# A hybrid mLSTM block on eight cores: head 0's steps one place later, another buffer rotation, and the norm diagonal on ScalarE

## The diff under test

Head 0's turn goes from behind head 1's first k part to behind its second, the outer product from behind the third k part to behind q, the outputs and the norm from behind q to behind o. Head 1's rows are broadcast behind the load of head 2's o tile instead of its q tile. The first two value tiles and the gate tile rotate over four raw buffers instead of two and then three, and the second value tile's rest is formed by VectorE. Head 0's weighted values are formed behind k_t, q_t. The last weighing and sum of the modulation tiles go behind a rounding or split of the first merge-gate tiles. The diagonal for the second norm is scaled by ScalarE in two operations. The rests of tiles a0 and a1 of the up projection are formed earlier.

```diff
-STEPS = {0: {}, 1: {("k", 0): ("turn -1",), ("k", 2): ("outer -1",), ("q", 0): ("out0 -1", "out1 -1", "norm -1")},
+STEPS = {0: {}, 1: {("k", 1): ("turn -1",), ("q", 0): ("outer -1",), ("o", 0): ("out0 -1", "out1 -1", "norm -1")},
          2: {("k", 0): ("turn_h -2",), **EVEN}}
...
 BROADCAST[TILE["k", 2]] = 0
+BROADCAST[TILE["o", 2]] = BROADCAST.pop(TILE["q", 2])
...
             elif n < TILE["mgm", KT - 1]:
-                b = n % RAW if w < 2 else (w - 2) % (RAW - 1)
+                b = n % RAW if w < 3 else w % (RAW - 1)
...
     if TILE["v", 0] <= n < TILE["mgm", 3]:      # by_pool
-        return True
+        return n != TILE["v", 0] + 1
...
# ScalarE
-            for i in sum_at(WEIGHED_AT, "k", H, 0):
-                weigh_tile(i)
             for j in range(KT):
                 n, e = TILE["mgm", j], ENTRY["mgm", j]
                 if j == KT - 1:
                     branch_hi(H - 1)
                 hi_split(n + AHEAD)
+                if j == 0:
+                    weigh_tile(SUMS - 1)
...
             hi_split(TILE["g", 0])
+            act.wait_ge(r2_ready, 1)
+            for b in range(NB):
+                ins = nc.scalar.mul(diag[:, b, :], ident[:, :], mean2[:, 1, b:b + 1])
+            ins.then_inc(diag_ready, 1)
...
# VectorE
                 if (kind, g) == ("o", 0):
                     gate_columns()
-                    weighted_values(0)
...
                     chain.step(vec.tensor_scalar(og[:, g % 2, :], og[:, g % 2, :], 1.0, None, ALU.add))
+                    if g == 0:
+                        weighted_values(0)
...
-            for i in sum_at(SUMMED_EARLY, "k", H, 0) + sum_at(SUMMED_LATE, "k", H, 1):
-                sum_tile(i)
+            sum_tile(SUMS - 2)
             for j in range(KT):
...
                 lo_split(TILE["mgm", j] + AHEAD)
+                if j == 1:
+                    sum_tile(SUMS - 1)
...
             for j in range(KT):
                 if TILE["wo", j] + AHEAD < TILE["a", 0]:
                     lo_split(TILE["wo", j] + AHEAD)
+                if j == KT - 1:
+                    lo_split(TILE["a", 1])
...
-            dve.wait_ge(r2_ready, 1)
-            vec.tensor_tensor(diag[:, :, :], ident[:, :].unsqueeze(1).broadcast_to([P, NB, P]),
-                              mean2[:, 1, :].unsqueeze(2).broadcast_to([P, NB, P]), ALU.mult).then_inc(diag_ready, 1)
-            lo_split(TILE["a", 1])
...
# GpSimd
-            for n in range(TILE["wm", 0] + AHEAD, TILE["a", 0]):
+            for n in range(TILE["wm", 0] + AHEAD, TILE["a", 0] + 1):
                 lo_split(n)
             pool.wait_ge(mean_ready, 1)
             gp.tensor_tensor(mean2[:, 1, :], mean2[:, 0, :], power[:, 0:NB], ALU.pow).then_inc(r2_ready, 1)
-            for name in ("a", 0), ("g", 0):
-                lo_split(TILE[name])
+            lo_split(TILE["g", 0])
```

## What the kernel has to compute

```python
p = hx @ w_in                                   # hx = rmsnorm(x) * (1 + scale) + shift
q, k = silu(conv3(p[q, k columns]));  v, gates, o = p[...]
h = mlstm_forward(q, k, v, gates) + mlstm_backward(q, k, v, gates)    # 8 heads x 128, context first
a = (rmsnorm_per_head(h) * mnorm_g * sigmoid(o)) @ w_m_out
b = (sb * conv3(sc * sx)) @ w_c_out             # short convolution branch
x = x + gate * ((sigmoid(gm) * a + sigmoid(gc) * b) @ w_o)
u = (rmsnorm(x) * (1 + scale2) + shift2) @ w_up # channel mixing
x = x + gate2 * ((gelu(conv3x3(u_a)) * u_g) @ w_down)
out = rmsnorm(x) * final_g
```

## The kernel as it stood

| | before |
|---|---|
| time, 3 runs | 793.9 us median (792.83 to 794.79) |
| profiled execution | 794.27 us, span 792.7 us on core 1 |
| spans of the 8 cores | 783.9 to 792.7 us |
| mean granted TensorE clock | 0.960 to 0.968 of full speed |
| TensorE busy | 732.6 us (92%) |
| VectorE busy | 525.9 us (66%) |
| ScalarE busy | 425.3 us (54%) |
| GpSimd busy | 364.4 us (46%) |
| TensorE's share of the chain that ended last | 57% |
| HBM traffic | 155 GB/s over the span |

### One profiled run, no edit

One profiled execution on the slowest core, in us unless ns is written; L12 is line 12 of the kernel. 1 busy time (PEld: TensorE's weight loads), 2 busy tenths in 40 slices (PEclk: granted clock), 3 DMA queues, 4 the chain that ended last, 5 costly groups with the idle time before them and its releaser, 6 DMA issues.

```text
span 792.7 us, 17119 instructions; the slowest of 8 cores (783.9 to 792.7 us)
## 1 busy us (share of the span) xinstructions
PE 732.6 (92%) x5434; PEld 694.6 (88%) x5434; DVE 525.9 (66%) x1044; ACT 425.3 (54%) x903; POOL 364.4 (46%) x363
## 2 busy tenths in 40 slices
PE   4788999998996999999999999998997969999995
PEld 3687999998985989989999989988997859999994
DVE  3577887420378676457754685458467688999996
ACT  5577653443544466546474565637435335666653
POOL 1025356555046255045323335046255457878873
PEclk9778999999998999999999999999999979999999
DMA  8976344645233764352345444231564446888850
GB/s 258 310 241 204 114 161 160 214 159 190 81 107 32 51 206 115 107 134 80 94 146 74 115 137 130 85 129 56 184 178 170 150 171 199 275 274 264 264 189 27
DMA packets 37783, 123.60 MB, mean 156 GB/s; under 512 B 4476, under 2 KB 8752, under 8 KB 37696
## 3 DMA queue, kind: packets, MB, share of 16 engines
q1 hardware_dynamic: 37088, 120.83, 50.5%
q0 software_dynamic: 544, 1.65, 0.9%
q10 hardware_dynamic: 64, 0.03, 0.0%
HBM read 121.94 MB, written 0.56 MB: 155 GB/s over the span
## 4 chain that ended last, share of the span: by engine, by line
PE 57%; DVE 17%; issue 11%; DMA 6%; ACT 4%; POOL 3%; DVEq 1%; SPq 0%; ACTq 0%; POOLq 0%
PE ps L556 15%; PE ps L558 15%; PE ps L557 15%; DMA w_raw<-in_wts 6%; PE ps L731 4%; DVE f_lo L1217 3%; DVE cv_a L1680 2%; POOL w_lo L1761 2%; ACT w_hi L912 1%; PE ps L626 1%; DVE cv_b L1680 1%; PE ps L742 1%; PE ps L715 1%; PE ps L721 1%; DVE w_lo L1217 1%
## 5 line engine op out<-in xcount | busy, mean ns | idle before, releaser
L1761 POOL TENSOR_TENSOR w_lo<-w_raw,w_hi 128x256 fp32r<-128x256 f32 x252 | 223.1, 917 | 287.0 <-ACT w_hi L912 287.0
L556 PE MATMUL ps<-h_hi,w_hi 128*128 128x256 f32 (+2 forms) x640 | 201.9, 316 | 4.5 <-POOL w_lo L1761 3.8
L557 PE MATMUL ps<-h_lo,w_hi 128*128 128x256 f32 (+2 forms) x640 | 197.1, 308 | 0.0
L558 PE MATMUL ps<-h_hi,w_lo 128*128 128x256 f32 (+2 forms) x640 | 197.0, 308 | 0.0
L912 ACT CAST w_hi<-w_raw 128x1024 fp32r<-128x1024 f32 x110 | 114.3, 1046 | 41.1 <-DMA w_raw<-in_wts 26.0
L556 PEld LDWEIGHTS ps<-h_hi,w_hi 128*128 128x128 f32 x640 | 122.9, 192 | 11.2 <-issue 5.6
L557 PEld LDWEIGHTS ps<-h_lo,w_hi 128*128 128x128 f32 x640 | 123.0, 192 | 5.5
L558 PEld LDWEIGHTS ps<-h_hi,w_lo 128*128 128x128 f32 x640 | 122.8, 192 | 5.7
L1217 DVE TENSOR_TENSOR w_lo<-w_raw,w_hi 128x1024 fp32r<-128x1024 f32 x47 | 61.5, 1310 | 42.1 <-ACT w_hi L912 41.4
L919 ACT ACTIVATE w_raw<-w_raw,cs 128x128 f32<-128x128 f32 x256 | 78.3, 393 | 3.6 <-DMA w_raw<-in_wts 3.6
L556 PE MATMUL ps<-w_hi,h_hi 128*128 128x256 f32 x240 | 67.8, 283 | 0.0
(11 more groups left out here) (291 smaller groups left out, 1799.8 us busy)
## 6 DMA issues: line engine op xcount, KB each, us to landing
w_raw<-in_wts SPq DMA_DIRECT2D x179, 512.0 KB, 4.7
f_raw<-in_wts SPq DMA_DIRECT2D x32, 512.0 KB, 4.9
x_in<-in_x SPq DMA_DIRECT2D x4, 512.0 KB, 7.0
x_in<-in_x SPq DMA_DIRECT2D x1, 2048.0 KB, 11.0
m_bc<-m_rows SPq DMA_DIRECT2D x16, 128.0 KB, 9.8
a_bc<-a_rows SPq DMA_DIRECT2D x16, 128.0 KB, 12.7
x_in<-in_ctx SPq DMA_DIRECT2D x1, 1024.0 KB, 7.1
x_win<-in_x POOLq DMA_DIRECT2D x1, 1024.0 KB, 11.2
```

Of the source, the lines that this page charges most:

```text
L556: mm(dst, s_hi, m_hi, start=first, stop=False)
L557: mm(dst, s_hi, m_lo, start=False, stop=False)
L558: return mm(dst, s_lo, m_hi, start=False, stop=last)
L1761: ins = gp.tensor_tensor(slots(n)[1][:, part], gates_raw(n)[:, part], slots(n)[0][:, part].bitcast(F32), ALU.subtract)
```

## Forecast, written ahead of the run

TensorE was taken to bound the kernel, idle only in a few places. Gains of 2 + 0.5 + 3.5 + 4 = 10 us, less about half a microsecond for colliding transfers, gave 784.5 us, range 779.5 to 789.5 us.

## On the chip

The kernel now needs 1.5% less time.

The changed kernel takes 0.9852 of the time before, 95% interval 0.9819 to 0.9884: with 793.9 us before that is 782.2 us, 11.7 us less (9.2 to 14.4). Its undisturbed runs took 781.3 and 782.5 us; two others were disturbed executions of one die and are left out.

What follows compares the result with a forecast made beforehand.

Steps and rivals of the forecast that it cites:

- four places: Idle places of TensorE the change acts on: first values 2, head 0 0.5, merge gates 3.5, diagonal 4 us.
- the first values: Ahead of the first values: a fourth buffer and VectorE's share of splits end TensorE's 2.1 us gate-tile wait, gaining 2 us.
- The heads: Head 0's turn: 10.5 us from the k_t wait and half clock, mostly given back at its last transposition; net 0.5 to 1 us.
- The merge gates: Fourth merge-gate tile: 3.2 us wait falls to about 0.7, plus about 1.5 us of half clock; gain 3.5 to 4 us.
- The diagonal: Second norm: two ScalarE scalings under 1 us replace VectorE's operation, for which TensorE waited 4.4 us; gain 4 to 4.5 us.
- all on the path: Second norm: the diagonal's whole 4 to 4.5 us counts, as the norm needs this row before anything else.
- fit into idle time ahead: Ahead of the second norm: the two splits leaving the diagonal's stretch fit into idle time; part of the 4 to 4.5 us.
- Collisions of transfers at the start of the channel mixing: Start of the channel mixing: transfers that then collide take about half a microsecond off the summed gain.
- The strongest way to the other side: Head 0's outputs, later in VectorE's queue, hold TensorE 12 us or more at the transposition, eating other gains: 795 us.

Runs made afterwards that it cites:

- first tiles: Kernel before plus only the four-buffer rotation of first value tiles and gate tile, and VectorE forming the second value tile's rest: ratio 0.9951, 3.9 us less.
- heads: Kernel before plus only head 0's steps one place later, its weighted values behind k_t, and head 1's broadcast behind head 2's o tile: ratio 0.9988.
- merge gates: Kernel before plus only the last weighing and its sum moved behind rounding and split of the merge-gate tiles: ratio 0.9948, 4.1 us less.
- diagonal: Kernel before plus only the diagonal on ScalarE and the rests of a0 and a1 formed ahead: ratio 0.9960, 3.2 us less.

## Afterwards

### Why the prediction was right on the whole, and where its steps missed

The forecast was 784.5 us, in a range from 779.5 to 789.5; the kernel took 782.2 us. It was a sum of four places where TensorE stood still. With each part put alone into the kernel before, they measured 3.9 us (first tiles), 0.9 us (heads), 4.1 us (merge gates) and 3.2 us (diagonal), 12.1 us together against 11.7 us (9.2 to 14.4) for all at once, so within the noise the parts add up. The main cause of the gain is three short waits of TensorE ahead of the first values, the fourth merge-gate tile and the second norm, with the half clock behind them: the median core stood still for 6 us less and ran at half clock for 10 us less. The largest wait of the four, 7.6 us, brought next to nothing. That the total came within 2.3 us of the forecast is in part luck: the first values were put 1.9 us too low, the diagonal about 1 us too high.

**The step that missed most: the first values, put at 2 us.** That was the wait of 2.1 us of one core, and the removed wait was named rightly. It measured 3.9 us (2.4 to 5.4). On the eight cores the wait was 1.8 to 3.1 us, and on the four where the clock fell behind it the products of these values took 34.0 instead of 32.4 us. The forecast counted the half clock behind the waits of head 0 and of the merge gates and left it out here; on core 1, the one that was read, the clock had stayed up. That is the term of the sum that was mis-sized most. About half a microsecond of the 3.6 us in this stage is in neither the wait nor the clock, and stays open.

**The heads, put at 0.5 to 1 us net, not 10.5.** This step held. The forecast followed VectorE's queue from the landing of the broadcast instead of stopping at the wait that goes away. With this part alone the kernel took 0.9988 (0.9965 to 1.0012) of the time: the wait of 7.6 us for k_t went, and one of 7.8 us for head 0's normed output came 28 us later, with the clock at 0.50 for 10.2 us around the first and for 6.8 to 10.2 us around the second. Part of it hangs on the place of one step: with that transposition moved one k part further, the stage of these heads fell from 108.9 to 105.9 us. The size of the wait was put at 7 us and measured 8.4 in the changed kernel. That VectorE's queue would end near 283 us was off, as it took the broadcast's landing from the kernel before (258.3 us); with the first values earlier it landed at 254.9 us and the queue ended at 279.5 us. Its length from the landing on, 24.7 us by the forecast, was 24.6 us.

**The merge gates, put at 3.5 to 4 us.** Right, a little small: 4.1 us (2.6 to 5.6) with this part alone, 4.3 us in the stage. The wait shrank to 0.4 us where 0.7 was forecast.

**The diagonal, put at 4 to 4.5 us, "all on the path".** TensorE had waited 4.4 us for this diagonal on the core that was read. The operation itself did as forecast: 4.9 us on VectorE of core 1 before, 0.7 us on ScalarE. The two rows of the kernel before that explain the 4.9 us are these, VectorE's and GpSimd's timelines of the same time:

```profile
635.37 4.87 DVE L1640 TENSOR_TENSOR diag<-ident,mean 128x256 f32<-128x256 f32 x1 [0.96 <-POOL mean L1837]
```

```profile
635.25 4.70 POOL L1761 TENSOR_TENSOR f_lo<-w_raw,f_hi 128x1024 fp32r<-128x1024 f32 x2
```

VectorE's operation ends when GpSimd's two are through, while a sum of squares of the same shape took 0.4 us a little earlier. The Trainium skill, "SBUF — State Buffer", section "SBUF: two separate sides", says that an operation of VectorE with two SBUF inputs and one of GpSimd that reads SBUF share a port pair, and that whichever starts first holds it for the whole instruction while the other is blocked; the trace agrees, with 4.87 us beside 4.70. The price isn't quite gone: the split of tile a0, now ahead of the norm, lies beside a squared sum of VectorE that takes 2.46 us there instead of 0.43.

Core 1 is not the usual case. Only on it and core 5 did VectorE's operation wait for both splits. On the other six cores it took 2.5 us, and the second split of GpSimd met VectorE's own split of tile a1 instead, which took 3.4 us where it takes 1.2 on core 1. This is core 3:

```profile
634.60 2.50 DVE L1640 TENSOR_TENSOR diag<-ident,mean 128x256 f32<-128x256 f32 x1 [0.96 <-POOL mean L1837]
637.02 3.43 DVE L1217 TENSOR_TENSOR f_lo<-w_raw,f_hi 128x1024 fp32r<-128x1024 f32 x1
```

There TensorE waited 2.0 us for the diagonal and 2.6 us more for the next row of VectorE, which came behind its split, 4.6 us in all against 4.4 us on core 1. So the size of the wait was read rightly from core 1, though not its form.

But only 3.2 us (1.6 to 4.8) were gained, 2.9 in the stage. Two steps fail. The first is that the two splits which leave this stretch "fit into idle time ahead". VectorE's split of tile a1 now stands ahead of its last operation on the residual, which starts 0.5 us after TensorE's last product of `wo` (that product ends at 623.49 us on core 5) and not 0.1 us, as before. These are its rows:

```profile
622.87 1.23 DVE L1222 TENSOR_TENSOR f_lo<-w_raw,f_hi 128x1024 fp32r<-128x1024 f32 x1 [0.17 <-DVE sqsum L1644]
624.01 0.48 DVE L1640 SCALAR_TENSOR_TENSOR x<-ps,mod_late,x 128x256 f32<-128x256 f32 x1
```

So TensorE's wait ahead of the norm grew from 1.9 to 2.3 us, on all eight cores.

The second is "all on the path, as the second norm needs this row before anything else". What TensorE does around this row took part of the gain back. On core 5, where the clock held up to here, the wait for the first operand of the channel mixing grew from 1.5 to 2.3 us. On the other seven cores the clock fell to half as well, and TensorE's program has the gate row's four products ahead of the diagonal's. At full clock they take 2.0 us and end just before the diagonal is ready; at half clock they take up to 3.8 us, as on core 1 of the changed kernel:

```profile
624.03 3.76 PE L820 MATMUL ps<-o_fin,ones 128*128 128x512 f32 x4
627.59 1.06 PE L842 MATMUL ps<-diag,ones 128*128 128x256 f32 x2
```

The diagonal's product started 3.0 to 4.4 us after the product of the squares' sums there, and 2.6 us after it on core 5. Before, the clock had dropped there on three cores too, but the diagonal was ready only after 4.3 us or more, so that slow gate row products lay hidden in the wait. From the product of the squares' sums to the first of the channel mixing it took 10.7 us before in the median, 8.2 after, and 6.9 on core 5.

**Collisions of transfers at the start of the channel mixing, put at half a microsecond.** Not seen: from the second norm to the first down product, no wait of TensorE in the changed kernel is for a weight tile on the slowest core, and from there to the end it took 129.7 us before and after.

**The strongest way to the other side, a wait of 12 us or more at the transposition.** It didn't come; the wait was 8.4 us. Its mechanism is the one that ate the gain of the heads.

What stays open: how much of the 8.4 us wait an earlier landing of the broadcast would take away, and how much another place for head 1's weighted values (4.0 us of VectorE's queue) or its k_t and q_t (some 2 us); no run has any of them. Running the gate row behind the diagonal wasn't tried.

### What to carry to other kernels

Price a wait of TensorE with the clock behind it, and read it on all cores: a wait of 1.8 to 3.1 us cost from 1.8 to 4.7 us here, by whether the clock fell, and the longer of them did not always make it fall. Before counting a removed wait as gain, follow the engine that was waited for to the next thing it owes: here VectorE's queue, tied to a transfer's landing, asked for the same 8 us one step later. Work that is moved out of a stretch can hold up the stretch ahead of it: the split moved ahead of the norm cost 0.4 us there. And when an operand comes sooner, look at what the waiting engine has in its own program ahead of its use, and price it at half clock too.

### What the runs showed of the hardware

- The granted clock of these waits: from within one of 7.6 to 8.4 us on it was at 0.50 (1.2 GHz) for 6.8 to 10.2 us on every core, behind one of 3.2 us for mostly 3.4 us, and behind one of 1.8 to 3.1 us for 3.4 us on four cores and not at all on the other four. From 264 to 549 us of the kernel before, with no wait of 1 us or more, it was 1.00 on all eight cores. The Trainium skill, "TensorE: Matmul & The Clock Gate", section "What's actually happening", has two states, 1.2 GHz when idle and 2.4 GHz when busy; the trace agrees, with 0.50 and 1.00.
- An operation of VectorE with two SBUF inputs took 0.42 us alone, 2.5 us beside one split of GpSimd, and 4.87 us on two cores beside two splits back to back.
- Four broadcasts of 128 KB each, issued from 242.8 to 244.7 us in the kernel before, landed one after another at 249.4, 252.9, 256.2 and 258.2 us, while a weight tile of 512 KB lands in 4.7 us in the median.
